# Last down projection of a hybrid decoder step: rounding and squaring by whole units, and the splitting work dealt out anew

### Which function is being tuned?

```python
x = x + jnp.square(jax.nn.relu(rms_norm(x, g_ffn) @ w_up)) @ w_down       # 1024 -> 4096 -> 1024
x = x + jax.nn.sigmoid(rms_norm(x, g_ple) @ w_ple_gate) * (p_emb @ w_ple) # 1024 -> 1024, 256 -> 1024
y = rms_norm(x, g_final)
```

### What does the change do?

1. In the last part the high part and the square are made for a whole unit of 1056 tokens at once on ScalarE, instead of for three chunks of 352; the squares go to one buffer of 1056 columns (before: two of 352). GpSimd makes the low part of units 0 to 6 a unit at a time and VectorE that of unit 7; VectorE adds a unit's squares in one operation.
2. The low part of `w_ple` moves from GpSimd (eight pieces) to VectorE (one operation, after the chunks of NP d0). The clearing of `rstd_bc` moves from VectorE to GpSimd.
3. The first two units of the gate weights: scaling by the gain and rounding move from GpSimd to ScalarE; GpSimd keeps the subtraction. The load of the second waits until the last squares are added, since their buffer lies in its place.
4. In the last pair the four weight sums t1 ... t4 come first on VectorE, ahead of the takes of c11, and GpSimd scales w21 and w22 earlier, between its low parts of p1, p2 and d0. The first two chunks of LAST d1 are added ahead of the low part of c12.

The declaration of one more semaphore (`h3_lo_last`) is left out below.

```diff
--- before.py
+++ after.py
@@ -2305,7 +2305,7 @@
     g.a.append((room("a2_hi", [P, 2, T], F32R), room("a2_lo", [P, 2, T], F32R)))
     room = Room(nc, RM)
     g.c = {name: room(name, [P, HALF]) for name in C_NAMES}
-    g.sq2 = room("h3_square", [P, 2, CH])
+    g.squares_of = Room(nc, RM + KD * P * BYTES)("h3_squares", [P, T])
     room = Room(nc, RW, RX)
     g.raw = [room(f"raw{n}", [P, Q]) for n in range(6)]
     g.e_hi, g.e_lo, g.e_sum = [], [], []
@@ -2326,7 +2326,7 @@
     g.p_hi = room("p_hi", [P, 2, T], F32R)
     g.p_t = Room(nc, room.next)("p_t_sb", [P, 2, T])
     g.p_lo = room("p_lo", [P, 2, T], F32R)
-    ple_stage = Room(nc, RM)("w_stage_ple", [P, 2, KD, P])
+    ple_stage = g.ple_stage = Room(nc, RM)("w_stage_ple", [P, 2, KD, P])
     g.ple_hg = Room(nc, RM + 4 * HALF * BYTES)("ple_hg", [P, 2, CH])
     ple_split = g.ple_w = Room(nc, RW, RX)("wu_ple", [P, 2, 3, KD, P], F32R)
     g.x = Room(nc, RX, RM)("x_res", [P, KD, T])
...
@@ -2375,8 +2375,9 @@
             sp.dma_start(g.wp[:, :, :], g.w_ple[0].rearrange("(k p) c -> p k c", p=P)).then_inc(g.wp_in, 16)
             sp.dma_start(g.p_t[:, :, :], g.p_t_d).then_inc(g.p_in, 16)
             sp.wait_ge(g.a_lo_s, 4 * NP)
-            for j in range(2):
-                sp.dma_start(ple_stage[:, j], columns(ple.w, j)).then_inc(g.w_loaded[j], 16)
+            sp.dma_start(ple_stage[:, 0], columns(ple.w, 0)).then_inc(g.w_loaded[0], 16)
+            sp.wait_ge(g.acc_s, 2 * NCH * KD)
+            sp.dma_start(ple_stage[:, 1], columns(ple.w, 1)).then_inc(g.w_loaded[1], 16)
             with sp.Fori(1, KD // 2) as i:
                 for j in range(2):
                     sp.wait_ge(g.w_split, i * 2 + ple.unit + j - 1)
@@ -2416,9 +2417,7 @@
             split_last(pool, g, ple_stage, ple_split, ple.unit)
             pool.wait_ge(g.stat_s, 4)
             inverse_root(pool, g, g.stat[:, :], g.stat[:, :], 1.0 / D, g.mean_s, 2, g.root_s)
-            pool.wait_ge(g.w_loaded[1], (ple.turn + 1) * 16)
-            pool.wait_ge(g.m_done, ENDS[-1])
-            split_ple(pool, g, ple_stage, ple_split, 1, ple.unit + 2)
+            low_of_gate(pool, g, 1)
             with pool.Fori(1, KD // 2) as i:
                 for j in range(2):
                     pool.wait_ge(g.w_loaded[j], (i + ple.turn + 1) * 16)
@@ -2863,10 +2862,16 @@
             for half in range(2):
                 low_late(pool, g, 5, half, g.late_lo_pool)
     for i in range(1, NP):
-        for name in PRODUCTS[:2] + DOWN[:1]:
-            low_entry(pool, g, i, name)
-        scale_quad(pool, g, i, "w21")
-        scale_quad(pool, g, i, "w22")
+        low_entry(pool, g, i, "p1")
+        if i == LAST:
+            scale_quad(pool, g, i, "w21")
+        low_entry(pool, g, i, "p2")
+        if i == LAST:
+            scale_quad(pool, g, i, "w22")
+        low_entry(pool, g, i, "d0")
+        if i < LAST:
+            scale_quad(pool, g, i, "w21")
+            scale_quad(pool, g, i, "w22")
         if i < LAST:
             for name in DOWN[1:]:
                 low_entry(pool, g, i, name)
@@ -2882,26 +2887,19 @@
 
 
     low_entry(pool, g, LAST, "d1")
+    pool.wait_ge(g.taken, takes_until(LAST, "c12f"))
+    pool.memset(g.rstd_bc[:, :], 0.0).then_inc(g.clear_s, 1)
     low_entry(pool, g, NP, "d0")
-    pool.wait_ge(g.p_hi_s, 1)
-    for n in range(8):
-        part = (slice(None), n // 4, slice(n % 4 * 256, n % 4 * 256 + 256))
-        done = pool.tensor_tensor(g.wp_lo[part], g.wp[part], g.wp_hi[part].bitcast(F32), ALU.subtract)
-    done.then_inc(g.wp_lo_s, 1)
     low_entry(pool, g, LAST, "d2")
     low_entry(pool, g, NP, "d1")
-    for n in range(NCH * KD):
-        if n == 6:
+    for m in range(KD - 1):
+        if m == 2:
             low_entry(pool, g, LAST, "d3")
             low_entry(pool, g, NP, "d2")
-        if n == 12:
+        if m == 4:
             low_entry(pool, g, NP, "d3")
-            pool.wait_ge(g.w_loaded[0], (g.steps[-1].turn + 1) * 16)
-            split_ple(pool, g, stage, split, 0, at + 1)
-        m, c = divmod(n, NCH)
-        cols = slice(c * CH, (c + 1) * CH)
-        pool.wait_ge(g.h3_hi_s, n + 1)
-        pool.tensor_tensor(g.h3[1][:, m, cols], g.x[:, m, cols], g.h3[0][:, m, cols].bitcast(F32), ALU.subtract).then_inc(g.h3_lo_s, 1)
+            low_of_gate(pool, g, 0)
+        low_of_unit_input(pool, g, m, g.h3_lo_s)
 
 
 def split_ple(pool, g, stage, split, j, n):
@@ -3093,6 +3091,9 @@
     low_quad(dve, g, 0, "c12")
     low_quad(dve, g, 0, "c11")
     for i in range(1, NP):
+        if i == LAST:
+            for name in ("t1", "t2", "t3", "t4"):
+                sum_weights(dve, g, i, name)
         take(dve, g, i, "c11+p2")
         take(dve, g, i, "c11f")
         if i < LAST:
@@ -3100,17 +3101,13 @@
             sum_weights(dve, g, i, "t1")
             add_down(dve, g, i, "d1")
             add_down(dve, g, i, "d2", (0,))
-        else:
-            add_down(dve, g, i, "d0", (0, 1))
-            sum_weights(dve, g, i, "t1")
-        for name in ("t2", "t3", "t4"):
-            sum_weights(dve, g, i, name)
-        if i < LAST:
+            for name in ("t2", "t3", "t4"):
+                sum_weights(dve, g, i, name)
             add_down(dve, g, i, "d2", range(1, 6))
             add_down(dve, g, i, "d3")
             low_quad(dve, g, i, "c11")
         else:
-            add_down(dve, g, i, "d0", range(2, 6))
+            add_down(dve, g, i, "d0")
         take(dve, g, i, "c22+x")
         take(dve, g, i, "c22f")
         if i == LAST:
@@ -3120,33 +3117,41 @@
         take(dve, g, i, "c21f")
         take(dve, g, i, "c12f")
         low_quad(dve, g, i, "c21")
+        if i == LAST:
+            add_down(dve, g, LAST, "d1", (0, 1))
         low_quad(dve, g, i, "c12")
-    dve.memset(g.rstd_bc[:, :], 0.0).then_inc(g.clear_s, 1)
     dve.memset(g.stat[:, :], float(D)).then_inc(g.stat_s, 1)
-    add_down(dve, g, LAST, "d1")
+    add_down(dve, g, LAST, "d1", range(2, 6))
     dve.wait_ge(g.clear_s, 2)
-    for n in range(NCH * KD):
-        if n == 6:
-            add_last_square(dve, g, n - 1)
+    for m in range(KD):
+        name = f"d{m // 2}"
+        if m == 2:
+            dve.wait_ge(g.p_hi_s, 1)
+            dve.tensor_tensor(g.wp_lo[:, :, :], g.wp[:, :, :], g.wp_hi[:, :, :].bitcast(F32), ALU.subtract).then_inc(g.wp_lo_s, 1)
+            add_down(dve, g, LAST, "d2")
             dve.wait_ge(g.p_hi_s, 2)
             dve.tensor_tensor(g.p_lo[:, :, :], g.p_t[:, :, :], g.p_hi[:, :, :].bitcast(F32), ALU.subtract).then_inc(g.p_lo_s, 1)
-            add_down(dve, g, LAST, "d2")
-        if n == 12:
-            add_last_square(dve, g, n - 1)
+        if m == 4:
             add_down(dve, g, LAST, "d3")
-        add_down(dve, g, NP, f"d{n // 6}", (n % 6,))
-        if n not in (0, 6, 12):
-            add_last_square(dve, g, n - 1)
-    add_last_square(dve, g, NCH * KD - 1)
-
-
-def add_last_square(dve, g, n):
-
-    cols = slice(n % 3 * CH, (n % 3 + 1) * CH)
-    dve.wait_ge(g.sq_s, NCH * KD + n + 1)
-    if n >= 3:
-        dve.wait_ge(g.acc_s, NCH * KD + n - 2)
-    dve.tensor_tensor(g.rstd_bc[:, cols], g.rstd_bc[:, cols], g.sq2[:, n % 2, :], ALU.add).then_inc(g.acc_s, 1)
+        add_down(dve, g, NP, name, range(m % 2 * 3, m % 2 * 3 + 3))
+        if m:
+            add_last_squares(dve, g, m - 1)
+    low_of_unit_input(dve, g, KD - 1, g.h3_lo_last)
+    add_last_squares(dve, g, KD - 1)
+
+
+def add_last_squares(dve, g, m):
+
+    dve.wait_ge(g.sq_s, NCH * (KD + m + 1))
+    if m:
+        dve.wait_ge(g.acc_s, NCH * (KD + m))
+    dve.tensor_tensor(g.rstd_bc[:, :], g.rstd_bc[:, :], g.squares_of[:, :], ALU.add).then_inc(g.acc_s, NCH)
+
+
+def low_of_unit_input(eng, g, m, done):
+
+    eng.wait_ge(g.h3_hi_s, m + 1)
+    eng.tensor_tensor(g.h3[1][:, m, :], g.x[:, m, :], g.h3[0][:, m, :].bitcast(F32), ALU.subtract).then_inc(done, 1)
 
 
 def copy_c(act, g, i, name):
@@ -3243,19 +3248,38 @@
     act.wait_ge(g.p_in, 16)
     act.activation(g.p_hi[:, :, :], g.p_t[:, :, :], ACT.Copy).then_inc(g.p_hi_s, 1)
     high_entry(act, g, NP, "d1")
-    for n in range(NCH * KD):
-        if n == 6:
+    for m in range(KD):
+        if m == 2:
             high_entry(act, g, LAST, "d3")
             high_entry(act, g, NP, "d2")
-        if n == 12:
+        if m == 4:
             high_entry(act, g, NP, "d3")
-        m, c = divmod(n, NCH)
-        x = g.x[:, m, c * CH:(c + 1) * CH]
-        act.wait_ge(g.x_added, CHUNK[NP, f"d{n // 6}"] + n % 6 + 1)
-        act.activation(g.h3[0][:, m, c * CH:(c + 1) * CH], x, ACT.Copy).then_inc(g.h3_hi_s, 1)
-        if n >= 2:
-            act.wait_ge(g.acc_s, NCH * KD + n - 1)
-        act.activation(g.sq2[:, n % 2, :], x, ACT.Square).then_inc(g.sq_s, 1)
+            act.wait_ge(g.e_ready, ENTRY[LAST, "d3"] + 1)
+            high_of_gate(act, g, 0)
+        act.wait_ge(g.x_added, CHUNK[NP, f"d{m // 2}"] + m % 2 * 3 + 3)
+        act.activation(g.h3[0][:, m, :], g.x[:, m, :], ACT.Copy).then_inc(g.h3_hi_s, 1)
+        if m:
```

(29 more changed lines are left out.)

### What does the profiler show before the change?

One profiled execution on the slowest core, in us unless ns is written; L12 is line 12 of the kernel. 1 busy time (PEld: TensorE's weight loads), 2 busy tenths in 40 slices (PEclk: granted clock), 3 DMA queues, 4 the chain that ended last, 5 costly groups with the idle time before them and its releaser, 6 DMA issues. The chain is left out here.

```text
span 1916.2 us, 35091 instructions
## 1 busy us (share of the span) xinstructions
PE 1840.3 (96%) x13805; PEld 1701.3 (89%) x13805; DVE 1017.6 (53%) x2111; ACT 659.3 (34%) x1296; POOL 715.5 (37%) x568
## 2 busy tenths in 40 slices
PE   8999999999899999899999999999999999999897
PEld 7977799998766667789999999999999999998897
DVE  5144122222848884885435755455555555558574
ACT  5232123233544444661124323333322222344112
POOL 5322123221514100105643644444544444449450
PEclk9999999999999999999999999999999999999998
DMA  7333386551012107206511322222222322240102
GB/s 239 101 130 111 108 241 190 166 173 62 12 34 62 29 27 213 75 2 207 164 45 44 132 91 92 97 98 89 94 100 89 133 93 94 94 155 12 34 23 91
DMA packets 170268, 193.84 MB, mean 101 GB/s; under 512 B 17530, under 2 KB 142298, under 8 KB 169474
## 3 DMA queue, kind: packets, MB, share of 16 engines
q1 hardware_dynamic: 152866, 161.85, 26.7%
q10 hardware_dynamic: 14816, 28.12, 4.1%
q0 software_dynamic: 2432, 1.74, 0.4%
HBM read 161.13 MB, written 63.97 MB: 117 GB/s over the span
## 5 line engine op out<-in xcount | busy, mean ns | idle before, releaser
L2853 POOL TENSOR_TENSOR e_lo<-raw,e_hi 128x512 fp32r<-128x512 f32 x160 | 225.9, 1416 | 263.4 <-ACT e_hi L2843 263.4
L2928 PE MATMUL bank<-k_hi,e_hi 128*128 128x264 f32 x896 | 256.9, 287 | 5.6 <-POOL e_lo L2853 5.6
L2930 PE MATMUL bank<-k_hi,e_lo 128*128 128x264 f32 x896 | 256.1, 286 | 0.0
L2929 PE MATMUL bank<-k_lo,e_hi 128*128 128x264 f32 x896 | 255.7, 285 | 0.0
L2953 PE MATMUL bank<-a_hi,e_hi 128*128 128x352 f32 x768 | 249.2, 325 | 5.8 <-DVE x_res L3066 4.1
L3066 DVE TENSOR_TENSOR x_res<-bank,x_res 128x352 f32<-128x352 f32 x384 | 196.7, 521 | 108.3 <-PE bank L2955 106.5
L2954 PE MATMUL bank<-a_lo,e_hi 128*128 128x352 f32 x768 | 247.9, 323 | 0.0
L2955 PE MATMUL bank<-a_hi,e_lo 128*128 128x352 f32 x768 | 247.8, 323 | 0.0
L2843 ACT ACTIVATE e_hi<-raw 128x512 fp32r<-128x512 f32 x160 | 100.2, 627 | 231.5 <-PE bank L2955 173.2
L2928 PEld LDWEIGHTS bank<-k_hi,e_hi 128*128 128x128 f32 x896 | 170.3, 190 | 6.1 <-issue 6.0
L2930 PEld LDWEIGHTS bank<-k_hi,e_lo 128*128 128x128 f32 x896 | 170.3, 190 | 0.0
(11 more groups left out here) (378 smaller groups left out, 4202.2 us busy)
## 6 DMA issues: line engine op xcount, KB each, us to landing
raw<-in_w_up SPq DMA_DIRECT2D x64, 256.0 KB, 2.8
raw<-in_w_down SPq DMA_DIRECT2D x64, 256.0 KB, 2.6
gate_d<-gate_out ACTq DMA_DIRECT2D x16, 528.0 KB, 3.8
f_gates<-gate_d ACTq DMA_DIRECT2D x24, 352.0 KB, 4.3
w_stage_gates<-in_w_in SPq DMA_DIRECT2D x16, 512.0 KB, 6.8
ws_ring<-in_cache_win_k SPq DMA_DIRECT2D x8, 1024.0 KB, 5.7
ws_ring<-in_cache_win_v SPq DMA_DIRECT2D x8, 1024.0 KB, 6.4
ls_keys<-in_cache_ckv SPq DMA_DIRECT2D x64, 128.0 KB, 2.2
```

Source lines behind the costliest of these rows:

```text
L2853: pool.tensor_tensor(g.e_lo[s][:, :], source_of(g, i, name), g.e_hi[s][:, :].bitcast(F32), ALU.subtract).then_inc(g.e_ready, 1)
L2928: pe.matmul(out, w[:, k], a, start=k == 0 and not onto, stop=False, skip_group_check=onto)
L2929: pe.matmul(out, w[:, k], b, start=False, stop=False, skip_group_check=onto)
L2930: last = pe.matmul(out, v[:, k], a, start=False, stop=k == 3, skip_group_check=onto)
```

### How long did it take before?

| quantity | value |
|---|---|
| median of 3 runs | 1919.87 us (1919.18 to 1920.1) |
| the profiled execution | 1917.9 us, span 1916.2 us |
| mean granted TensorE clock | 0.99 |
| TensorE matmul busy | 1840.3 us, 96% |
| TensorE weight load busy | 1701.3 us, 89% |
| VectorE busy | 1017.6 us, 53% |
| GpSimd busy | 715.5 us, 37% |
| ScalarE busy | 659.3 us, 34% |

### What did the forecast say?

TensorE was taken to bound the kernel, so gains come only from idle time and clock: 1.0 + 1.3 + 2.2 + 1.7 + 1.2 + 1.2 = 8.6 us off 1919.87, predicting 1911.3 us, range 1907 to 1916.

### Faster or slower?

The kernel needs nearly the same time, 0.26% less.

The changed kernel takes 1913.89 us (median of 10 runs, 1911.73 to 1915.86) against 1919.11 us for the kernel before (10 runs beside it). The ratio is 0.9974, 95% interval 0.9965 to 0.9983: 5.2 us faster.

A forecast was written before the change was run, and what follows sets the result against it.

The forecast's parts named there:

- last pair's weight differences first: First stretch: TensorE's 1.02 us wait for the last pair's first weight difference goes once the differences come first; 1.0 us.
- first chunks of LAST d1 added early: Second stretch: 1.32 us of idle, from VectorE adding these chunks behind a low part and the clearing, goes; 1.3 us.
- stretch of LAST d2: idle time and clock: Third stretch: 4.16 us of idle falls to 2, saving 2.2 us, plus 1.7 of the clock's 1.8 us.
- small stalls in the rest of the down projection: Between 1740 and 1765 us: a less loaded VectorE should end TensorE's small stalls, about 1.2 us.
- start of the embedding stage: Embedding's first stretch: GpSimd does 4.8 us less, so VectorE's first add, 2.13 us beside it, may run alone; 1.2 us.
- Step 1: Last pair and LAST d1: waits of 1.02 us (weight difference) and 1.32 us (late adds) go, saving 1.0 and 1.3 us.
- Step 2: LAST d2: GpSimd's 6.2 us goes, VectorE gets a 3 us w_ple block, 2 us idle stays; saves 2.2 and 1.7 us.
- Step 3: Last down projection: whole-unit squares take 8 x 1.3 us instead of 22.7; small stalls of about 1.2 us end.
- Step 4: Embedding's beginning: with less GpSimd work on gate unit 1, the first add may run alone, saving 1.2 us.
- the waits for the norm's factors: Embedding stage: these waits were expected to stay, so no gain was counted for them.
- The strongest way to miss: Long VectorE operations idle TensorE over 4 us at low clock; unit 1's later load costs 3 us: about 1919 us.

### Why was the prediction right in its direction and too high in its size?

**The main cause.** The changed kernel is 5 us faster (1919.11 to 1913.89 us, ratio 0.9974, 0.9965 to 0.9983) because its other changes of scheduling take idle time from TensorE. It isn't 8 to 9 us faster because the low part of w_ple, moved from GpSimd to VectorE, lies beside GpSimd's work on whole units, and VectorE is held for 7.25 us ahead of the adds that free PSUM banks. In the traces the last pair, the last down projection and the embedding stage together go from 230.87 to 224.87 us. With w_ple's low part alone put into GpSimd's idle time the kernel took 1910.59 us (ratio 0.9958, 0.9941 to 0.9974), 3.3 us less by the medians, and those stages took 220.06 us, 4.8 us less, of which 4.3 us fall in the last down projection.

Where the 6.0 us of the traces come from, and what was forecast for each:

| step | forecast | measured |
|---|---|---|
| last pair's weight differences first | 1.0 | 1.27 |
| first chunks of LAST d1 added early | 1.3 | 1.6 |
| stretch of LAST d2: idle time and clock | 2.2 + 1.7 | 0.14 |
| small stalls in the rest of the down projection | 1.2 | 1.15 |
| start of the embedding stage | 1.2 | 1.83 |

LAST d1 and LAST d2 are down products of the last pair but one. The measured column is how far the same operation starts earlier than before: 2.90 us at the last add of LAST d1 (1721.51 to 1718.61), 3.04 at the last of LAST d2 (1739.24 to 1736.20), 4.19 at the norm's sums, 6.02 at the last sum of features. The third step came out 3.8 us short and the others 1.2 us over, so it is partly by this balance that the total lay near the forecast.

**Step 1, the last pair and the early adds: held.** The prediction said that the 1.02 us wait for the first weight difference and the 1.32 us wait for late adds go. Both went. With this part alone put on the kernel before, the last pair was shorter by the same 1.27 us and the down projection by 1.6 us. The timed runs of that kernel show 0.9995 (0.9985 to 1.0004), so the step is confirmed in the trace and not in the median.

**Step 2, the stretch of LAST d2: failed.** The prediction sized it as 4.16 us of idle falling to 2, with most of a 1.8 us loss by the clock won back, 3.9 us in sum. Measured: idle 4.54 us, the granted clock again at 0.5 for about 3 us after the wait, that is 1.2 GHz where 2.4 is full, and nothing won. The terms that failed are the lengths of two VectorE operations. A unit's squares were put at 1.3 us and w_ple's low part at 3 us; they took 2.88 and 4.51. Alone they are 1.26 and 2.29 us: this was measured with GpSimd held back until w_ple was done, and the wait fell to 0.81 us and the kernel to 1910.57 us (ratio 0.9953, 0.9936 to 0.997). So both are long because GpSimd subtracts whole units of h3 (two in 5.88 us) at the same time.

The traces show the two engines taking turns. VectorE's squares began 0.71 us after a GpSimd operation of 2.48 us and ended 1.11 us after it; the next GpSimd operation then took 3.44 us, and w_ple's low part ended 2.15 us after that one. GpSimd's 512-column subtraction grows from 1.30 to 3.31 us in the same way, while VectorE's adds out of PSUM stay at 0.51 to 0.53 us beside GpSimd. The page "SBUF — State Buffer" of the Trainium skill, section "Who interferes with whom", says that a VectorE instruction with two SBUF inputs contends with a GpSimd instruction that reads SBUF, that the port pair they share is locked exclusively, and that a VectorE instruction with at most one SBUF input, outside the 2-port performance modes, does not contend. The traces agree, by the durations just given. The kernel before had a 3.1 us p_lo, close to the forecast's 3 us for w_ple, and that row already held such a wait: in the changed kernel p_lo, at 2112 columns, took 2.35.

The prediction also took four PSUM banks as 3.8 us of slack, which was too much. Counted from the end of VectorE's last add to the start of its next, holds of 3.19, 3.51, 3.88 and 7.25 us in three of the kernels gave waits of 0.50, 0.81, 1.18 and 4.54 us, each the hold less 2.7 us; the kernel before, held for 5.24 us by squares and p_lo, waited 2.47 us. TensorE itself worked on for 3.27 us in the changed kernel, but a bank is free only when the next add, 0.5 us long, is done. And 2.7 us is what remains when the banks are nearly empty at the start. With chunks of 352 columns again, where the adds come 1.19 us apart and TensorE needs 0.96 us for a chunk, a hold of 4.8 us gave a wait of 4.08. A long hold costs the clock as well: after waits of 0.81 and 1.18 us the granted clock stayed at 1.00, after 2.47 and 4.54 us it was 0.5.

**Step 3, whole-unit squares and small stalls: right in the result, wrong in the size of the squares.** The eight squares took 17.0 us in place of 22.7, not the 10.4 of the prediction, since six of them lie beside GpSimd (2.18 to 2.88 us each) and two do not (1.25 and 1.26). Yet with chunks of 352 columns again and everything else of the change kept, the kernel took 1916.48 us (ratio 0.9984, 0.9975 to 0.9994), 2.6 us more by the medians and 1.9 by the ratios, and the down projection 2.8 us more. With chunks VectorE, in order, waits between adds for ScalarE's next square (3.7 us in sum, 2.77 of it at the first), and TensorE has waits of 1.0 and 1.1 us that the changed kernel has not; a unit's squares come a whole unit later, when they are long done. From 1740 to 1770 us TensorE's weight loads were idle for 2.02 us before and 0.82 after, and its matmuls in that time rose from 188 to 195.

**Step 4, the start of the embedding stage: held, and under-sized.** The prediction said that GpSimd's shorter work on gate unit 1 leaves VectorE's first add alone. With scaling and rounding of that unit put back on GpSimd, the kernel took 1916.99 us, about 3 us more, and the embedding stage 2.05 us more. The forecast counted one operation; in the kernel before two stood beside GpSimd, which was then splitting gate unit 2: the add (2.13 us, now 0.66) and the sum of squares (2.07, now 0.53). TensorE's waits for VectorE's `ple_tmp` fell from 2.7 to 1.0 us. The prediction also said that the waits for the norm's factors stay. One of them grew, from 2.51 to 2.96 us: VectorE's `f_diag` took 3.49 us in place of 3.04, beside GpSimd's low part of gate unit 1.

**The strongest way to miss** that the prediction named had two parts. The first, that long VectorE operations starve TensorE of banks for over 4 us at a low clock, did happen. The second, a late load of gate unit 1 that costs 3 us, did not: that unit's high part was ready at 1774.28 us, 9.7 us ahead of the first sigmoid. The other gains outweighed the starving, so the time stayed on the faster side.

What stays open: the profiled executions show 6.0 us between the kernels and the medians 5.2. The first 1664 us differ by up to 3.2 us from execution to execution, which is more than most parts of this change. How the whole-unit gain divides between fewer operations and the later wait for ScalarE was not tried.

### What carries over to other kernels?

Before an operation moves to an idle engine, ask what it stands beside there, and whether it delays the operation that frees another engine's buffers. What counts is the longest uninterrupted hold against the buffers that are free at that moment, here 7.25 us against 2.7 us, and not the engine's load. Where the buffers were filling up already, a hold of 4.8 us cost almost as much as 7.25 us. Take an operation's length from a row where it ran alone, and add a neighbour's remaining time if the two take turns; a duration in the profile may contain such a wait already. Batching small operations can pay because it lets an in-order engine wait for a result that is already there.

### What did the runs show of the hardware?

- VectorE and GpSimd take turns on subtractions and sums with both inputs in SBUF: 1056 columns took VectorE 1.26 us alone and 1.8 to 2.9 beside GpSimd, 2048 columns 2.29 and up to 4.51, 2112 columns 2.35 and up to 4.04. A wait moved from one operation shows up at the next: with GpSimd held back for w_ple, p_lo took 4.04 us.
- VectorE's scaling of one SBUF tensor by a per-partition factor suffers as well: 0.40 us alone, 2.54 beside GpSimd.
- The profile counts these waits as busy time of the waiting engine: from 1725 to 1730 us of the changed kernel VectorE is shown as busy for 5.00 of 5 us with two operations that alone take 1.26 and 2.29 us.
